# Multiplying norm-scaled weights by the raw x at the head of both norms, and splitting the attention transposes by key half

**Profiler page.** The page is one execution under the profiler, slowest core; times in us unless marked ns, Lnnn a source line. Parts: engine busy times, 40 slices in busy tenths (PEclk is TensorE's granted clock), DMA queues, the critical chain, the costliest instruction groups (busy, mean ns, idle before and its releaser), DMA issues.

```text
span 4145.2 us, 57240 instructions
## 1 busy us (share of the span) xinstructions
PE 3919.9 (95%) x21558; PEld 2920.3 (70%) x21558; DVE 1355.4 (33%) x2893; ACT 637.0 (15%) x1281; POOL 248.1 (6%) x418
## 2 busy tenths in 40 slices
PE   8889999989989999999998999999889899999998
PEld 5577677755568888866656776876556688887665
DVE  3355323444143333200043552244431433331001
ACT  2223101343000000000021220024420000000000
POOL 2000000102000000000011000011020000000000
PEclk9999999999989999999998999999999899999998
DMA  5500111326411111211124002122182111112121
GB/s 133 26 2 1 30 54 32 96 78 219 139 42 41 40 48 43 71 47 42 36 78 16 1 7 57 31 64 80 63 296 72 31 50 40 40 40 93 29 62 42
DMA packets 292335, 250.59 MB, mean 60 GB/s; under 512 B 38973, under 2 KB 252033, under 8 KB 290833
## 3 DMA queue, kind: packets, MB, share of 16 engines
q1 hardware_dynamic: 262832, 145.42, 14.7%
q0 software_dynamic: 29280, 102.17, 7.2%
HBM read 214.70 MB, written 32.83 MB: 60 GB/s over the span
## 4 chain that ended last, share of the span: by engine, by line
PE 86%; DVE 6%; issue 3%; ACT 1%; DMA 1%; SPq 1%; another core or an unknown queue 0%; DVEq 0%; POOL 0%; ACTq 0%; POOLq 0%
PE ps L890 82%; PE ps L894 4%; DMA ring<-in_w_out 1%; SPq L581 1%; SPq L580 1%; DVE hT L2412 1%; ACT wd L2778 0%; DVE hT L1752 0%; DVE xT L1949 0%; DVE big L1994 0%; DVE big L1992 0%; DVE big L1996 0%; DVE big L1987 0%; DVE wd L1989 0%
## 5 line engine op out<-in xcount | busy, mean ns | idle before, releaser
L890 PE MATMUL ps<-hT,ring 128*128 128x352 f32 (+2 forms) x3840 | 1081.4, 443 | 18.9 <-DMA ring<-in_w_out 8.2
L890 PEld LDWEIGHTS ps<-hT,ring 128*128 128x128 f32 (+1 forms) x3840 | 708.1, 189 | 325.2 <-issue 20.7
L890 PE MATMUL ps<-big,wd 128*128 128x352 f32 (+3 forms) x2576 | 701.9, 432 | 16.1 <-DVE big L1994 7.1
L890 PEld LDWEIGHTS ps<-big,wd 128*128 128x128 f32 (+2 forms) x2576 | 456.9, 190 | 257.6 <-issue 16.1
L890 PE MATMUL ps<-xT,ring 128*128 128x264 f32 (+1 forms) x1536 | 349.6, 372 | 11.4 <-DVE xT L2440 11.4
L890 PEld LDWEIGHTS ps<-xT,ring 128*128 128x128 f32 (+1 forms) x1536 | 272.0, 185 | 61.3 <-DVE xT L2440 12.2
L890 PE MATMUL ps<-hT,wd 128*128 128x264 f32 x1056 | 258.3, 388 | 0.0
L890 PEld LDWEIGHTS ps<-ring,hT 128*128 128x128 f32 (+1 forms) x2304 | 239.6, 183 | 13.9 <-issue 12.7
L890 PE MATMUL ps<-ring,hT 128*128 128x128 f32 (+1 forms) x2304 | 242.0, 275 | 2.6 <-ACT xT L2657 2.6
L890 PEld LDWEIGHTS ps<-hT,wd 128*128 128x128 f32 x1056 | 202.2, 192 | 35.1
L2481 DVE TENSOR_TENSOR xT<-ps,xT 128x1056 f32<-128x1056 f32 x16 | 20.1, 1258 | 598.6 <-PE ps L890 598.6
(11 more groups left out here) (388 smaller groups left out, 3605.1 us busy)
## 6 DMA issues: line engine op xcount, KB each, us to landing
ring<-in_w_in SPq DMA_DIRECT2D x60, 512.0 KB, 3.8
ring<-in_w_gate SPq DMA_DIRECT2D x44, 512.0 KB, 4.3
ring<-in_w_up SPq DMA_DIRECT2D x44, 512.0 KB, 4.1
wd<-in_w_down SPq DMA_DIRECT2D x16, 1408.0 KB, 7.1
x_kept<-xT POOLq DMA_DIRECT2D x32, 528.0 KB, 3.8
xT<-x_kept POOLq DMA_DIRECT2D x32, 528.0 KB, 9.7
big<-in_cache_fox_k SPq DMA_DIRECT2D x48, 256.0 KB, 4.4
big<-in_cache_fox_k POOLq DMA_DIRECT2D x48, 256.0 KB, 5.1
```

The lines of the kernel that those rows point to most:

```text
L890: return pe.matmul(out, lhsT, rhs, start=start, stop=stop, skip_group_check=True)
```

**Timings so far.**

| | before |
| --- | --- |
| median of 3 runs | 4136.1 us (4135.58 to 4139.42) |
| the profiled execution's own time | 4146.77 us |
| its span in the profile | 4145.2 us |
| TensorE (PE) matmul busy | 3919.9 us, 95% |
| TensorE weight load (PEld) busy | 2920.3 us, 70% |
| VectorE (DVE) busy | 1355.4 us, 33% |
| ScalarE (ACT) busy | 637.0 us, 15% |
| chain that ended last | PE 86%, DVE 6%, issue 3%, ACT 1%, DMA 1% |
| granted TensorE clock, mean | 0.976 of full speed |

**Reference program.**

```python
m, ... = mixer(rms_norm(x, lp['ln_mix_g']), ...)   # w_in projection, forgetting attention, RWKV-7, retention, w_out
x = x + m
h = rms_norm(x, lp['ln_ffn_g'])
x = x + (jax.nn.silu(h @ lp['w_gate']) * (h @ lp['w_up'])) @ lp['w_down']
```

**Modification.**

- First norm of each layer: VectorE multiplies the first job's weights by `ln_mix_g` in place (`first_weights_scaled`). The first job multiplies them by `xT` (`first_rows`), and the sum of the last tile and the spreading of the inverse root stand between its matmuls. ScalarE copies the inverse root to `mix_inv`; the eviction of the first job multiplies by it. `hT` is made from `mix_inv`, for the second job on.
- Second norm: the first gate tile of the first pair is multiplied from scaled weights and `xT`, the second from `hT`, in plain form: 64 matmuls in place of 56 with sums. The token sums (T3, T1, T2, T4) are made for the up half of this pair.
- ScalarE's table for Ln and Exp is asked for ahead of the wait for the last sum.
- Prompt attention: pieces are ordered by key half first; those of keys 0 to 511 are transposed ahead of the values of block i-1, into a doubled buffer, the others after them.

```diff
-        pieces = lambda i: [(hh, c) for hh in range(2) for c in range(1 + i // 4)]
+        pieces = lambda i: [(hh, c) for c in range(1 + i // 4) for hh in range(2)]
...
             with pe.Fori(0, DEPTH) as l:
-                norm_rows(2 * l)
+                pe.wait_ge(mix_gain_in, l + 1)
...
+                def first_rows(b, ks):
+
+                    for k in ks:
+                        if b == 0 and k == KT - 1:
+                            pe.wait_ge(evac[1], l * HALF + 1)
+                        last = mm(ps[:, b, 0:TB], ring[:, 0, k, :], xT[:, k, TB * b:TB * b + TB], k == 0, k == KT - 1)
+                    return last
+
+                first_rows(0, range(KT))
+                norm_sum(2 * l, KT - 1)
+                first_rows(1, range(4))
+                pe.wait_ge(n_act, NRM_ACT.at(2 * l, "rstd"))
+                for b in range(4):
+                    last = mm(ps[:, 3 + b, 0:TP], share[32 * b:32 * b + 32, :], nrs[32 * b:32 * b + 32, :])
+                NRM_PE.mark(last, n_pe, "rows")
+                first_rows(1, range(4, KT))
+                first_rows(2, range(KT)).then_inc(gemm_done, 1)
+                pe.wait_ge(mix_inv_rms, l + 1)
...
                     for i in QB:
                         if ahead(i):
                             scores(u, ahead(i))
+                        probs(u, i, 0)
                         if i:
                             values(u, i - 1)
...
-                        probs(u, i)
+                        probs(u, i, 1)
...
+                def gate_of_first_pair():
+
+                    FF_G.start()
+                    pe.wait_ge(gain_in, l + 1)
+                    pe.wait_ge(*evac_at(l, J_FF - 2))
+                    pe.sem_inc(passed, 1)
+                    gate_piece(xT, 0, x_bank[0], 0, range(KT))
+                    norm_sum(2 * l + 1, KT - 1)
+                    gate_piece(xT, 0, x_bank[1], 1, range(4))
+                    pe.wait_ge(n_act, NRM_ACT.at(2 * l + 1, "rstd"))
+                    for b in range(4):
+                        last = mm(ps[:, 3 + b, 0:TP], share[32 * b:32 * b + 32, :], nrs[32 * b:32 * b + 32, :])
+                    NRM_PE.mark(last, n_pe, "rows")
+                    FF_G.mark(gate_piece(xT, 0, x_bank[1], 1, range(4, KT)), ff_gate, "x0")
+                    gate_piece(xT, 0, x_bank[2], 2, range(KT))
+                    FF_G.mark(gate_piece(xT, 0, x_bank[3], 3, range(KT)), ff_gate, "x1")
...
+                    for n in range(4):
...
+                        last = gate_piece(hT, 1, 3 + n, n, range(KT))
```

More of the change, by code:

```diff
@@ L490, in build @@
         FP_PE = Steps("0S0", "0S1",
-                      *[y for u in PAIRS_Q for y in [f"{u}ko"] + [x for i in QB for x in of_pair(u, ([f"S{ahead(i)}"] if ahead(i) else []) + ([f"V{i - 1}"] if i else []) + piece_names(i, None))]
+                      *[y for u in PAIRS_Q for y in [f"{u}ko"] + [x for i in QB for x in of_pair(u, ([f"S{ahead(i)}"] if ahead(i) else []) + piece_names(i, None)[:2] + ([f"V{i - 1}"] if i else []) + piece_names(i, None)[2:])]
                         + ([f"{u + 1}S0", f"{u + 1}S1"] if u < 3 else []) + [f"{u}rt", f"{u}V{NTT - 1}", f"{u}R"]])
@@ L513, in build @@
         FF_PE = Steps(*[f"{u}{c}{x}" for u in "gu" for c in range(2) for x in ("P1", "P6", "P5", "P7", "P2", "P3", "P4")])
-        FF_T = Steps(*[f"{c}{x}" for c in range(2) for x in (*names("h", KT), "T3", "T1", "T2", "T4")])
+        FF_T = Steps(*[f"{c}h{k}" for c in range(2) for k in range(KT)], *[f"{c}{x}" for c in range(2) for x in ("T3", "T1", "T2", "T4")])
+        FF_G = Steps("x0", "x1", "h0")
+        GATE_PE, GATE_DVE, GATE_ACT = 14, 10, 6
         FF_S = Steps(*[f"{u}{i}" for u in "gu" for i in range(4)])
@@ L978, in x_sums @@
                     b = a // TP
-                    for k in range(KT):
-                        last = mm(ps[32 * b:32 * b + 32, 6, a - TP * b:e - TP * b], ones[:, 0:32], xsq[t % 2][:, k, a - P * t:e - P * t], k == 0, k == KT - 1)
+                    for k in range(KT - 1):
+                        last = mm(ps[32 * b:32 * b + 32, 6, a - TP * b:e - TP * b], ones[:, 0:32], xsq[t % 2][:, k, a - P * t:e - P * t], False, False)
                 if t < NTT:
@@ L983, in x_sums @@
                 else:
-                    last.then_inc(n_pe, KT)
+                    last.then_inc(n_pe, KT - 1)
             for t in range(NTT + 1):
@@ L997, in _ @@
             x_sums(NTT)
-            NRM_PE.seen = KT
             with pe.Fori(0, DEPTH) as l:
-                norm_rows(2 * l)
+                NRM_PE.start()
+                NRM_PE.seen = KT - 1
+                pe.wait_ge(mix_gain_in, l + 1)
+                pe.wait_ge(evac[0], l * HALF + 1)
+                pe.sem_inc(passed, 1)
+                def first_rows(b, ks):
[14 more added lines that the diff above has]
+                pe.wait_ge(mix_inv_rms, l + 1)
                 PR_PE.start()
@@ L1043, in _ @@
                 beside = {2: gates_of_first, 3: gates_of_second, 4: key_norms}
-                for j in range(J_R, J_FQ):
-                    job_fm(l, j, h_tile, norm=2 * l if j == J_R else None, between=beside.get(j))
+                for j in range(J_R + 1, J_FQ):
+                    job_fm(l, j, h_tile, norm=2 * l if j == J_R + 1 else None, between=beside.get(j))
                 pos = lambda h: 2 * (h % 2) + h // 2
@@ L1526, in values @@
                             r = slice(HD * hh, HD * hh + HD)
-                            last = mm(ps[r, 6 + i // 4, P * (i % 4):P * (i % 4) + P], vp[u][:, k, r], ptt[:, hh, k, :], k == 0, k == i)
+                            last = mm(ps[r, 6 + i // 4, P * (i % 4):P * (i % 4) + P], vp[u][:, k, r], ptt(i, hh, k, k + 1).rearrange("p a b -> p (a b)"), k == 0, k == i)
                     FP_PE.mark(last, fp_pe, f"{u}V{i}")
@@ L1656, in _, with gate_piece @@
                         norm_sum(2 * l + 1, j - J_OUT - 1)
-                norm_sum(2 * l + 1, KT - 1)
-                norm_rows(2 * l + 1)
                 fq = lambda q: l * PAIRS + q
+                half_tokens = lambda n: slice(NH * (n % 2) + TP * (n // 2), NH * (n % 2) + TP * (n // 2) + TP)
+                x_bank = (0, 1, 2, 7)
+                def gate_piece(src, slot, bank, n, ks):
+                    for k in ks:
+                        if src is xT and n == 0 and k == KT - 1:
+                            pe.wait_ge(*evac_at(l, J_FF - 1))
+                        last = mm(ps[:, bank, 0:TP], ring[:, slot, k, :], src[:, k, half_tokens(n)], k == 0, k == KT - 1)
+                    return last
+                def gate_of_first_pair():
+                    FF_G.start()
+                    pe.wait_ge(gain_in, l + 1)
+                    pe.wait_ge(*evac_at(l, J_FF - 2))
+                    pe.sem_inc(passed, 1)
+                    gate_piece(xT, 0, x_bank[0], 0, range(KT))
+                    norm_sum(2 * l + 1, KT - 1)
+                    gate_piece(xT, 0, x_bank[1], 1, range(4))
+                    pe.wait_ge(n_act, NRM_ACT.at(2 * l + 1, "rstd"))
+                    for b in range(4):
+                        last = mm(ps[:, 3 + b, 0:TP], share[32 * b:32 * b + 32, :], nrs[32 * b:32 * b + 32, :])
[3 more added lines that the diff above has]
+                    FF_G.mark(gate_piece(xT, 0, x_bank[3], 3, range(KT)), ff_gate, "x1")
+                    pe.wait_ge(loaded[1], l * (16 * JOBS // RING) + 16 * (J_FF // RING + 1))
+                    pe.wait_ge(inv_rms, l * 2 + 2)
+                    for n in range(4):
+                        if n % 2 == 0:
+                            pe.wait_ge(ff_t, FF_T.at(l, f"{n // 2}h{KT - 1}"))
+                            pe.sem_inc(passed, 1)
+                        last = gate_piece(hT, 1, 3 + n, n, range(KT))
+                        if n == 1:
+                            FF_G.mark(last, ff_gate, "h0")
+                    last.then_inc(ff_pe, GATE_PE)
                 def product(it, u, c, name, bank, first):
@@ L1670, in pair_of_tiles @@
                     FF_PE.start()
-                    for u in "gu":
+                    if first:
+                        FF_PE.seen = GATE_PE
+                    for u in "u" if first else "gu":
                         pe.wait_ge(ff_s, FF_S.at(it, f"{u}3"))
@@ L1676, in pair_of_tiles @@
                                 pe.wait_ge(ff_act, FF_ACT.at(it, f"g{c}s11"))
-                            if first and u == "g":
-                                pe.wait_ge(ff_t, FF_T.at(l, f"{c}h3"))
                             product(it, u, c, "P1", 0, True)
-                            if first and u == "g":
+                            if first:
                                 pe.wait_ge(ff_t, FF_T.at(l, f"{c}T2"))
@@ L1690, in pair_of_tiles @@
                             pe.wait_ge(ff_dve, FF_DVE.at(it, f"{u}{c}c22"))
-                            if first and u == "g":
+                            if first:
                                 pe.wait_ge(ff_t, FF_T.at(l, f"{c}T4"))
```

(98 more changed lines are left out.)

36 lines of the change are left out of this document (26 added, 10 removed).

**Outcome.** The kernel now needs 1.3% less time.

The changed kernel takes 4084.0 us (median of 4, 4081.2 to 4090.2) against 4136.5 us (4135.6 to 4139.4) for the kernel before, measured beside it (median of 4): 52.5 us less, ratio 0.9872 with a 95% interval of 0.9857 to 0.9886. The two profiled executions are further apart: 4146.8 us and 4081.2 us, spans 4145.2 and 4079.6.

A forecast was written before the change was run, and what follows sets the result against it. TensorE was taken to bound the kernel, nearly idle at each norm. First norms 19 us, second norms 31 and prompt attention 8 sum to 58 us saved, so 4078 us, range 4064 to 4100.

The forecast's parts named there:

- Second norm: Gap before gate and up: first gate half ends after 31.5 us instead of 47, saving 15.5 us a layer, 31 in all.
- First norm of layer two: Gap before the eight RWKV jobs: first job (24 matmuls, 14.4 us) runs at once; one job less 2 us saved, 12 us.
- First norm at the start of the run: Layer one's first norm: the gap is shorter, 38.05 to 50.99, so filling it saves about 7 us.
- Prompt attention: Transposes wait 12.2 us a layer for ScalarE's copies; most moves to second key half; 1 us a head pair, 8 in all.
- The stages behind shift with the first norm: Stages behind the first norm move with it, since their vector work follows the jobs' evictions; no separate size given.
- The strongest way to the other side: Four norms: VectorE's late work and parameter loads hold TensorE 15 us each, plus eight matmuls a layer: about 4145 us; slower 0.03.

**Why the prediction was right, and where it missed.**

The forecast was 4078 us, 58 us less, with 4064 to 4100 as range; measured were 4084 us, 52.5 us less. The main cause of the gain is that TensorE has useful matmuls in the time in which the second norm's inverse root and normed tiles are made. Undoing this part alone brought the time from 4084.0 to 4115.9 us; by the ratios to the kernel before, measured beside each, that is 31 of 53 us. Undoing the first norm's part alone cost 14 us, undoing the new order of the prompt attention 6 us. The three make 51 us, though the last is within what the intervals allow as noise.

**Second norm, forecast 15.5 us a layer, 31 us in all.** Right. The forecast gave the new first half 31.5 us; in the trace it runs from 1171.28 to 1202.51, 31.2 us. The stage from the output projection to the end of gate and up gained 18.2 and 17.3 us in the traces, about 2 us a layer more than forecast. The clock behind the gap, which I had left out, goes with that: 0.85 in the first 12 us behind it in the kernel before (1205 to 1217), 1.00 in the changed one. By time it is 31 us.

**First norm of layer two, forecast 12 us.** Right: 139.8 us from the down projection to the end of the eight jobs became 128.0, 11.8 us less. One job of 14.4 us moved into the gap. The normed tiles begin 10.5 us behind the down projection, where they began 8.2 us behind it, and TensorE waits for nothing longer than 0.4 us up to the end of the jobs.

**First norm at the start of the run, forecast 7 us.** This is the term that was mis-sized: the jobs end 1.7 us earlier, and with the old form put back they ended no later (170.6 against 171.0 us). Even the 1.7 us are x arriving earlier in that trace: from the transposes of its last full tile to the end of the jobs are 140.7 us before and 140.6 after. The gap was there as I had read it. But the new form needs the gain before the first matmul, and VectorE waits for all sixteen parameter loads ahead of a tile of x, 5.5 us. In the kernel before the vectors were wanted only behind the last tile, where the loads had landed, so its trace showed no wait for them. In the changed kernel with a wait for the gain's own load alone, the jobs ended at 162.3 us, 8.7 us earlier, of which x's arrival gave 1.3; the other 7.4 us are the 7 of the forecast. The Trainium skill, page "DMA: Bandwidth & Descriptors", section "Rules for kernel authors", says that a transfer whose last dimension is strided becomes one descriptor an element. These loads put single numbers on 128 partitions, and the trace agrees as far as it goes: the first 60 us of the kernel before have 10217 packets under 512 B, and issuing one 4 KB vector held the queue for 15.87 us in the changed kernel. But the other three 4 KB vectors of this kind took 0.74, 1.59 and 1.74 us to issue there, so their form alone does not explain the 15.87 us.

**Prompt attention, forecast 1 us a head pair, 8 us in all.** The size came out near by luck, by way of two errors that cancel. The copies still stand behind an exponential in ScalarE's order, and most of the wait for them stayed, as forecast: it went from 19.5 to 17.9 us a layer. That is 0.4 us a pair and not 1. The stage gained 7.0 and 7.3 us all the same, 1.8 us a pair, most of it in TensorE's busy time (151.7 to 145.8 us in layer one), which the forecast had not touched. Part of that is clock: it rose from 0.96 to 0.98. Of the 14.3 us, 7.4 were given back by the sample attention behind it. In layer one TensorE ran 38 instructions there in 10.27 us instead of 5.64, at a granted 0.58. Over both stages the traces gain 0.5 and 6.5 us; by time the order is worth 6 us, and the intervals with and without it overlap.

**The stages behind shift with the first norm.** Right for the norm itself: with the old form put back the stretch behind it took 269.0 and 265.9 us, about as the 266.5 and 266.8 of the changed kernel. But the first RWKV chunks took 5.1 and 6.5 us less in the trace of after, which nobody forecast.

**The strongest way to the other side, 15 us of waits at each norm for VectorE's late work and the parameter loads.** It did not happen at three of the four norms: the waits left are 0.8 us at the second norm of either layer and 0.4 us at the first norm of layer two. At the start of the run it did in part: the parameter loads came in front of TensorE, which waited there for 5.5 us. Its 4145 us also count the eight extra matmuls a layer once more, about 7 us in all, which the 64 matmuls of the sum already held.

**Is it the clock?** No. Matmuls that fill the gaps but compute nothing brought the mean granted clock from 0.976 to 0.986 and the time of the kernel before to 4129 us, not to 4084. At the second norm they gave 1.7 and 3.1 us of the 17 to 18. The Trainium skill, page "TensorE: Matmul & The Clock Gate", section "What's actually happening", describes an engine that is at half rate by default and is let go by activity. The traces agree: 0.50 from 1187 to 1193 us in the kernel before, in which TensorE had 8 instructions, and 1.00 throughout that norm in the changed kernel. But VectorE was busy with the normed tiles and token sums for 17.7 of the 18 us from 1187 to 1205, and for as much with the clock held up by fillers (1182 to 1200). TensorE had to follow it, so a faster clock there bought little.

**What stays open.** Between the end of the RWKV jobs and the last chunk the kernel before needs 271.6 to 273.6 us in two traces, the changed kernel 266.5 and 266.8, the kernel with filler matmuls 262.9 and 259.9, and the changed kernel with its own wait for the gain, on a chip where the kernel before has 273, 271. It is not the form of the first norm (269.0 and 265.9 with the old form), nor one of the other two parts (266.8 and 263.8 with the second norm undone, 268.3 and 267.5 with the prompt attention undone). What it is stays open. The first traces of the two kernels differ there by 11.6 us, which is near the 13 us by which the traces differ more than the medians, but that the one explains the other is not shown.

**What to carry to other kernels.**

A norm in front of a projection need not stop TensorE: scale the weights by the gain, multiply the raw x, and apply the inverse root at the eviction. Here it paid even at 64 matmuls instead of 56, in a gap of 27 us. Whether more or fewer tiles would pay better was not tried. When an operand is needed earlier than before, look at when it lands and what its wait stands in front of: a wait for sixteen loads, of which one was needed, took the whole gain of one norm. And follow a gain through the next stage before it is counted: half the prompt attention's was given back there.

**What the hardware showed that I had not expected.**

- The mean granted clock says little of the time: 0.985 at 4084 us and 0.986 at 4129 us. Where VectorE's chain set the length, as in the last 18 us of the second norm's gap, the stretch was as long at full clock as at half.
- The clock of the changed kernel fell to 0.52 from 989 to 991 us and 0.50 from 991 to 999, after 4 us in which TensorE was busy for 2.11 us. The kernel before, busy for 2.11 of 4 us at the same place in the program, kept 1.00, and so did the changed kernel with the old order of the prompt attention (2.12 of 4 us).
- The kernel before takes 4136.5, 4141.0 and 4151.0 us (medians) on three occasions, the last two on different chips: a spread of 0.35%. A change of a few microseconds needs the kernel before measured beside it. Between occasions even ratios leave doubt: the changed kernel and its form with the gain's own wait took 4084.0 and 4084.8 us on two of them, at ratios of 0.9872 and 0.9837, and which of the two comparisons holds was not tried.
